# The turn of an expert's last hidden group moves ahead by one part, and its eviction ahead of a split

**Profile.** The page is one execution under the profiler, slowest core; times in us unless marked ns, Lnnn a source line. Parts: engine busy times, 40 slices in busy tenths (PEclk is TensorE's granted clock), DMA queues, the critical chain, the costliest instruction groups (busy, mean ns, idle before and its releaser), DMA issues.

```text
span 1574.9 us, 22031 instructions
## 1 busy us (share of the span) xinstructions
PE 1502.0 (95%) x7900; PEld 1247.7 (79%) x7900; DVE 1071.9 (68%) x1031; ACT 882.1 (56%) x977; POOL 153.4 (10%) x160
## 2 busy tenths in 40 slices
PE   6999999899999999999999999999999999999995
PEld 6996657799999954578878888888888888888884
DVE  5667323654544425645478888888898888888884
ACT  4453122553342233445477777777777777777773
POOL 2022002020000011101152000100001010000100
PEclk8999999999999999999999999999999999999998
DMA  9432332255554388301099999999999999999991
GB/s 296 148 108 88 134 104 108 54 159 152 141 133 145 113 289 258 117 2 53 17 388 402 387 384 390 382 388 381 395 388 384 391 382 388 393 383 388 382 345 48
DMA packets 240977, 393.13 MB, mean 250 GB/s; under 512 B 11524, under 2 KB 110551, under 8 KB 240887
## 3 DMA queue, kind: packets, MB, share of 16 engines
q1 hardware_dynamic: 234214, 372.32, 66.2%
q0 software_dynamic: 6448, 19.73, 4.2%
q10 hardware_dynamic: 256, 0.34, 0.1%
HBM read 367.38 MB, written 26.28 MB: 250 GB/s over the span
## 4 chain that ended last, share of the span: by engine, by line
PE 80%; DVE 4%; ACT 3%; issue 2%; DMA 2%; SPq 0%; DVEq 0%; POOL 0%; POOLq 0%; ACTq 0%
PE bank L1462 27%; PE bank L1480 14%; PE bank L1235 10%; PE bank L957 5%; PE bank L1256 4%; PE bank L1063 4%; PE bank L1269 3%; PE bank L1466 3%; PE bank L942 2%; PE bank L933 2%; ACT part L1955 1%; PE bank L1490 1%; DMA view<-in_moe_w 1%; PE bank L1169 1%; PE bank L1319 1%
## 5 line engine op out<-in xcount | busy, mean ns | idle before, releaser
L2618 DVE TENSOR_TENSOR part<-view,part 128x2048 fp32r<-128x2048 f32 x264 | 604.5, 2291 | 87.5 <-ACT part L1955 87.1
L1955 ACT ACTIVATE part<-view 128x2048 fp32r<-128x2048 f32 x264 | 506.5, 1919 | 134.3 <-PE bank L1462 77.2
L1462 PE MATMUL bank<-part,xg 128*128 128x512 f32 x1920 | 451.9, 392 | 2.5 <-ACT view L1592 2.1
L1462 PEld LDWEIGHTS bank<-part,xg 128*128 128x128 f32 x1920 | 359.0, 188 | 77.3 <-issue 2.2
L1480 PE MATMUL bank<-part,hidT 128*128 128x512 f32 x1056 | 248.1, 390 | 6.8 <-DVE hidT L2669 6.8
L1480 PEld LDWEIGHTS bank<-part,hidT 128*128 128x128 f32 x1056 | 197.5, 188 | 49.3 <-DVE part L2618 8.3
L1235 PE MATMUL bank<-hT,ffn_w 128*128 128x320 f32 x1056 | 155.5, 309 | 2.6 <-DVE view L2096 2.6
L1235 PEld LDWEIGHTS bank<-hT,ffn_w 128*128 128x128 f32 x1056 | 155.0, 188 | 3.1 <-DVE view L2096 2.9
L957 PE MATMUL bank<-h,e_tile 128*128 128x320 f32 x576 | 87.9, 314 | 9.8 <-DVE e_tile L2063 9.8
L957 PEld LDWEIGHTS bank<-h,e_tile 128*128 128x128 f32 x576 | 86.1, 191 | 11.0 <-DVE e_tile L2063 11.0
L1256 PE MATMUL bank<-gT,ffn_w 128*128 128x320 f32 x528 | 77.6, 309 | 0.0
(11 more groups left out here) (313 smaller groups left out, 1591.6 us busy)
## 6 DMA issues: line engine op xcount, KB each, us to landing
view<-in_moe_w SPq DMA_DIRECT2D x528, 512.0 KB, 11.5
view<-in_ffn_w SPq DMA_DIRECT2D x44, 512.0 KB, 5.2
slots<-view SPq DMA_DIRECT2D x5, 2560.0 KB, 21.2
view<-in_even_w_in SPq DMA_DIRECT2D x6, 2048.0 KB, 10.5
view<-in_ffn_w SPq DMA_DIRECT2D x8, 1408.0 KB, 6.3
view<-in_attn_w_in SPq DMA_DIRECT2D x3, 2048.0 KB, 7.9
view<-in_xattn_w_k SPq DMA_DIRECT2D x2, 2048.0 KB, 10.2
view<-in_xattn_w_v SPq DMA_DIRECT2D x2, 2048.0 KB, 8.6
```

The source lines that it names most:

```text
L1462: ins = mm(H[g][w], xg[x][:, at], part[u % 3][r][:, (2 * c + w) * 512:(2 * c + w + 1) * 512], start=begin and n == 0, stop=done and n == 2)
L1955: A(part[u % 3][0], RAW[u % DEEP], ACT.Copy).then_inc(sg("split_hi"), 1)
L2618: V.tensor_tensor(part[u % 3][1], RAW[u % DEEP], part[u % 3][0].bitcast(F32), ALU.subtract).then_inc(sg("split_lo"), 1)
```

**Starting point.**

| what | before |
|---|---|
| time, median of 3 runs | 1577.28 us (1574.32 to 1579.51) |
| span of the profiled execution | 1574.9 us |
| TensorE matmuls busy (PE) | 1502.0 us (95%) |
| VectorE busy (DVE) | 1071.9 us (68%) |
| ScalarE busy (ACT) | 882.1 us (56%) |
| 830 to 1570 us: PE, DVE, ACT busy of 740 us | 721.56, 643.65, 541.97 |
| 830 to 1570 us: granted TensorE clock, bytes moved | 0.99 of full speed, 369 GB/s |
| share of the chain that ended last | PE 80%, DVE 4%, ACT 3% |

**Task.**

```python
def swiglu(h, w1, w3, w2):
    return (jax.nn.silu(h @ w1) * (h @ w3)) @ w2      # w1, w3: 1024 x 2816, w2: 2816 x 1024

def moe_swiglu(h, router, w1, w3, w2):
    logits = (h @ router).astype(F32)
    top_v, top_i = lax.top_k(logits, TOP_K)
    gates = jax.nn.softmax(top_v, axis=-1)
    gate_full = jnp.sum(jax.nn.one_hot(top_i, N_EXPERTS, dtype=F32) * gates[..., None], axis=-2)
    out = jnp.zeros(h.shape, F32)
    for e in range(N_EXPERTS):
        out = out + gate_full[..., e:e + 1] * swiglu(h, w1[e], w3[e], w2[e]).astype(F32)
    return out
```

**Patch.** The hidden values of group 5 are turned behind part 30 instead of part 31; the next tokens are still turned behind part 31. ScalarE's and VectorE's `hidden(i, 5)`, which follow part 29, now stand ahead of the split of part 32 in both lists instead of behind it. With the turn, the eviction of the turned values (`hidden_high`, `hidden_low`) stands behind part 30, ahead of the split of the next pass's part 0, instead of ahead of the next tokens' eviction and the split of part 1. The groups 0 to 4 keep their order.

```diff
-    TURN_AFTER = {PARTS.index(("up", g + 1, UPS[g + 1] // 2 - 1)): g for g in range(5)} | {PARTS.index(("down", 4, 1)): 5}
+    TURN_AFTER = {PARTS.index(("up", g + 1, UPS[g + 1] // 2 - 1)): g for g in range(5)} | {PARTS.index(("down", 4, 0)): 5}
...
                 if u in TURN_AFTER:
                     turn_hidden(i, TURN_AFTER[u])
-                    if TURN_AFTER[u] == 5:
-                        turn_selected(i + 1)
+                if u == NP - 2:
+                    turn_selected(i + 1)
...
             if u == NP - 2 and then is not None:
                 gathered_high(i + 1, 0)
                 gathered_high(i + 1, 1)
+            if UP_END.get(u) == 5:
+                hidden(i, 5)
             if then is not None:
                 high(*then)
-            if u in UP_END:
+            if UP_END.get(u, 5) < 5:
                 hidden(i, UP_END[u])
...
             if u == NP - 2 and then is not None:
                 gathered_low(i + 1, 0)
                 gathered_low(i + 1, 1)
+            if UP_END.get(u) == 5:
+                hidden(i, 5)
             if then is not None:
                 low(*then)
-            if u in UP_END:
+            if UP_END.get(u, 5) < 5:
                 hidden(i, UP_END[u])
```

**Outcome.** Change in run time: -0.58%.

| | before | after |
|---|---|---|
| time, median | 1577.50 us (5 runs, 1574.32 to 1579.51) | 1569.81 us (5 runs, 1569.32 to 1570.64) |
| ratio | | 0.9942, 95% interval 0.9928 to 0.9955 |
| span of the profiled execution | 1574.9 us | 1568.9 us |
| TensorE busy, 830 to 1540 us of the span | 702.96 of 710 us | 709.72 of 710 us |

The kernel became 7.7 us faster by the medians, 9.1 us by the ratio (7.1 to 11.4); the quotient of the two medians, 0.9951, lies inside the interval. In the profiled executions the experts begin at different times: their first matmul starts at 800.78 us before and at 802.86 us after, by stages that the change doesn't touch. From that matmul to the end of the span it is 774.1 us before and 766.0 us after, 8.1 us less.

A forecast was written before the change was run, and what follows sets the result against it. TensorE was taken to bound the experts, and so the kernel from about 800 us. Removed waits of 7 x 0.95 + 0.2 = 6.8 us, less 7 x 0.1, gave 6.1 us: 1571.2 us, range 1567.5 to 1576.0.

The forecast's parts named there:

- What bounds the tail: Experts stage: TensorE bounds it; its only regular wait, for the last part's low half, is 6.8 us over eight passes.
- What the wait was made of: Pass tail: TensorE stands 0.95 us until ScalarE and VectorE have evicted and split the turned hidden values.
- The size of the saved time: Pass tails: turns issued one part earlier save 0.95 us in seven passes and some 0.2 us in the last.
- The new wait: Earlier turns on TensorE wait 0 to 0.2 us for VectorE's product; 0.1 us taken off in each of seven passes.
- The sum: Whole kernel: 7 x 0.95 + 0.2 = 6.8 us, less 7 x 0.1, gives 6.1 us, or 1571.2 us.
- Weights: Experts' transfers: a shorter pass asks for weights faster, so a few tenths of a us may go back to waits.
- The product ahead of the split: Before part 32's split: activation (0.46 us) and product (0.48 us) go first; split ends near 986.9, needed at 989, nothing lost.
- The way to the other side: Delayed splits make turns wait 0.5 us and next splits late; with starved transfers costs about 3 us, 1580 us.

**Why the prediction was right in its direction and short in its size.**

The main cause of the 7.7 us: at the end of each of the first seven passes TensorE no longer stands still, ahead of the last of the 33 weight parts, for the low half of the turned hidden values. Two thirds of that was VectorE's split standing in front of the eviction that makes the low half, and a third the chain from the turn to that eviction; the change moved the eviction ahead of the split and the turn ahead by a part. From the first down part of group 4 to the next pass's first matmul it was 10.46 us and is 9.33 us, 1.13 us less, so 7.9 us in seven passes; the last pass gives 0.34 us (6.85 us to 6.51 us from that down part to the last part). That is 8.3 us by these tails, where the whole expert stage became 8.1 us shorter and the runs 7.7 us by their medians.

- **What bounds the tail.** The prediction said that TensorE bounds the experts and that its one regular wait (6.8 us over eight passes, 0.95 us each in seven) would go. Right: after the change TensorE was busy 709.72 of the 710 us from 830 to 1540 us, 702.96 before, and a full pass took 93.36 us for 94.50 us.
- **What the wait was made of.** The prediction had TensorE stand until ScalarE and VectorE had evicted the turned values, and it noted that only some 0.2 us was lost in the last pass, "where no split stands in the way". It did not price that split in the seven other passes, and gave the whole gain to the turn's earlier place. That step was incomplete. Moving only VectorE's eviction ahead of its split of the next pass's first part, with TensorE's and ScalarE's lists as before, cut the distance from the first turn of the tokens to the last part from 1.99 us to 1.19 us. So 0.80 us of the wait was VectorE's 2.29 us split standing in front of an eviction whose input was already there. The whole expert stage became 5.6 us shorter by this, of the 8.1 us of the change; the runs show 3.8 us (1.4 to 6.0) of 9.1 us by their ratios. The other 0.40 us of the 1.20 us that the change wins is the chain itself (turn, high half, low half, matmul), which the earlier turn hides: with it the distance is 0.79 us. The last pass of the kernel before shows the same two shares, as no split stands in VectorE's way there: the distance was 1.18 us and the idle time 0.15 us.
- **The size of the saved time, missed.** The prediction counted the idle time, 0.95 us a pass. The idle time starts at the recorded end of the last turn, 988.64 us in the second pass (the trace's matmul ends are modelled). A matmul that was ready did not wait for that end: after the change it started 0.79 us behind the first turn of a group of turns that lasts 1.03 us. So 0.24 us of overlap came on top in each pass, 1.7 us in seven, and the last pass gave 0.34 us instead of 0.2 us.
- **The new wait, missed.** The prediction took 0.1 us a pass off for the earlier turns waiting for VectorE's product. The product ended at 985.85 us and the turns started at 986.02 us, 2.73 us behind the start of the down part; before, the two down parts took 5.45 us, so 2.73 us is a part's own time. TensorE's matmuls waited for nothing there; the weight load waited 0.15 us, hidden under them. What the new place did cost is 0.06 us a pass (5.72 us for two down parts and two turns, 5.66 us before).
- **The sum.** The prediction had 7 x 0.95 + 0.2 - 0.7 = 6.1 us, and 1571.2 us; measured were 7.7 us and 1569.81 us. With the terms as they turned out it is 7 x (1.20 - 0.06 - 0.01) + 0.34 = 8.3 us; the 0.01 us is the last part's own time, 2.82 us for 2.81 us. The overlap that was not counted and the new wait that did not come both made the forecast gain too small, by 1.7 and 0.7 us. That the split's share was not priced did not touch the sum, because the change moved the turn and the eviction together; for either one alone the prediction gave no time.
- **Weights, right.** The prediction said that a few tenths may go back to waits for weights. The second pass gave back 0.28 us: ScalarE waited 1.29 us for a transfer at 925 us (0.48 us before), the split behind it came late, and two up parts in a row took 5.88 us, for 5.61 us before.
- **The product ahead of the split.** The prediction had it as the price that makes the earlier turn possible. Both sides were shown: with the product moved and the turn left behind the second down part, the time was the same (ratio 0.9999, 0.9989 to 1.0008); with the turn moved and the product left behind the split, TensorE waited 2.02 us ahead of the turns and the kernel was 10.9 us slower (ratio 1.0069). The earlier product without the earlier turn gained nothing, and the earlier turn without the earlier product lost.
- **The way to the other side** (splits so late that the turns wait 0.5 us, and starved transfers that cost some 3 us) did not come. The split of the last part ended at 988.23 us, 1.6 us before it was used. What did bring a loss is one place in VectorE's list: with the low half put back behind the split in the changed kernel, the wait was 1.42 us and the ratio to the kernel before 1.0023, though the turn stood as early as ever.

The Trainium skill, "PSUM — Partial Sum Buffer", section "Engine vs sequencer instructions", says that the queues of ScalarE and VectorE are strict FIFO and that matmuls start and complete in program order. For VectorE two pairs of kernels that differ in the place of one of its instructions agree: from the tokens' first turn to the last part it was 1.99 us and 1.19 us in one pair, 0.79 us and 2.46 us in the other.

The Trainium skill, "TensorE: Matmul & The Clock Gate", section "Step-by-step: what each phase is for", says that the draining of one matmul overlaps the filling of the next, and that a matmul without a successor can't hide its drain. The trace agrees for eight 128-column turns followed by a 512-column matmul: the 512-column one started 0.79 us behind the first turn where it was ready, and the turns' own records, whose ends are modelled, last 1.03 us.

**What to carry to other kernels.**

When TensorE waits for an evicted tile, look first at what the evicting engine did while its input lay ready: here a 2.29 us split stood in front of a 0.42 us eviction, and moving the short one ahead gave 5.6 of the 8.1 us by which the experts' stage became shorter, without touching TensorE's list. To issue the producer earlier helps only when every link of its chain (here activation, product, turn, high half, low half) moves ahead of the long work on its own engine; one link left behind turned the gain into a loss twice. And where the next matmul will be ready in time, count a removed wait of TensorE as the idle time plus what it can overlap of the matmul before it, here 0.95 + 0.24 us.

**What the runs showed of the hardware that was not expected.**

After the change the transfers have little lead left over TensorE. The waits of the queue that issues the weights, from 1000 to 1560 us, where a wait means that the ring of raw buffers was full; the kernel before:

```profile
SPq L696 <- DVE part L2618: 39.7, 29, 3.1
SPq L701 <- DVE part L2618: 13.8, 11, 1.7
```

and after:

```profile
SPq L701 <- DVE part L2620: 0.8, 1, 0.8
```

Before, the loads ran ahead and the queue stood 53.5 us at a full ring, most of it late in the stage; after, 0.8 us. Over full passes the traffic is the same in both:

```profile
988.00:1083.00 95.00, 94.05 (x432) 77.77 (x430) 84.45 (x49) 71.39 (x50) 4.53 (x4) 1.00 1.04 387
```

```profile
988.00:1082.00 94.00, 94.00 (x431) 77.76 (x430) 84.54 (x50) 71.46 (x49) 4.54 (x4) 1.00 1.04 387
```

(The stretch, its length, busy time and instructions of PE, PEld, DVE, ACT and POOL, the granted clock, the DMA share and GB/s; the kernel before first.) TensorE is busy in all 94 us at the full granted clock, and 387 GB/s arrive either way. A pass that is 1.2% shorter asks for the same bytes sooner; that this used up the lead is what the rows suggest. ScalarE's waits for weights between 815 and 1560 us rose only from 11.2 to 13.5 us. One chain of them held TensorE in the kernel after, in the second pass:

```profile
925.21 1.92 ACT L1955 ACTIVATE part<-view 128x2048 fp32r<-128x2048 f32 x1 [1.29 <-DMA view<-in_moe_w]
926.67 5.88 PE L1462 MATMUL bank<-part,xg 128*128 128x512 f32 x24
927.17 2.29 DVE L2620 TENSOR_TENSOR part<-view,part 128x2048 fp32r<-128x2048 f32 x1 [0.83 <-ACT part L1955]
929.51 2.61 PEld L1462 LDWEIGHTS bank<-part,xg 128*128 128x128 f32 x12 [0.39 <-DVE part L2620]
```

The weight load waited 0.39 us for the late split, and the two parts took 5.88 us, for 5.61 us before. That a further gain on TensorE would now be held by the transfers is what these rows suggest; no run here tried it.

In the six profiled executions the granted clock was full from at most 5 us behind the first matmul of the experts' stage to the last matmul, but for one place, in the kernel with the turn moved and the product left behind the split. TensorE had stood 2.07 us there, and for the 3.41 us behind that its clock was 0.50 of full speed (1.2 GHz), which made the turns and the down part behind them 1.6 us longer (4.61 us for 3.03 us in the second pass). The seven other waits ahead of the turns in that execution, of 2.0 us each, were followed by the full clock. What decides between the two is not shown.
